# Stick-breaking sweep: one product from Pool to VectorE, and the weight products ahead of the scans

### Which function is being tuned?

```python
z = jnp.einsum('bhqd,bhkd->bhqk', qi, kf) * scale
mask = kpos[None, :] < qpos[:, None]
log_beta = jax.nn.log_sigmoid(z)
log_one_minus = jnp.where(mask, jax.nn.log_sigmoid(-z), 0.0)
tail = lax.cumsum(log_one_minus, axis=3, reverse=True) - log_one_minus
w = jnp.where(mask, jnp.exp(log_beta + tail), 0.0)
return jnp.einsum('bhqk,bhkd->bhqd', w, vf)
...
up = jnp.square(jax.nn.relu(hm @ w_up))
x = x + (up @ w_down)
```

### What does the change do?

VectorE computes the product g that Pool computed, at the start of a unit's weight products, and in each slot these come ahead of the scans of the next unit. ScalarE's wait for g goes to VectorE's counter. Pool keeps its 1 cast of a weight chunk in every fourth unit while casts are left, and waits for beta only there.

```diff
@@ ScalarE, sigmoids(u)
             if u >= 2:
                 act.wait_ge(dve_done, at['scan', u - 2])
-                act.wait_ge(pool_done, at['g', u - 2])
+                act.wait_ge(dve_done, at['g', u - 2])
@@ VectorE
         def products(u):
             t, pr, i, j, nb, s0 = UNITS[u]
             n = nb * 64
-            dve.wait_ge(pool_done, at['g', u])
-            dve.wait_ge(dve_done, at['scan', u])
+            dve.wait_ge(act_done, at['beta', u])
+            w = WQK[u % 4][:, 0:nb * 256].rearrange("p (h b two c) -> p h b two c", h=2, two=2, c=64)[:, :, :, 1, :]
+            o = OMB[u % 2][:, 0, :, 1:1 + nb * 64].rearrange("p h (b c) -> p h b c", c=64)
+            tt(w, w, o, ALU.mult, 'g', u)
+            dve.wait_ge(dve_done, at['g', u])
             for hh in range(2):
                 w = WQK[u % 4][:, hh * 2 * n:(hh + 1) * 2 * n].rearrange("p (b two c) -> p b two c", two=2, c=64)
                 r = RUN[u % 2][:, hh, 0:n].rearrange("p (b c) -> p b c", c=64).unsqueeze(2).to_broadcast([128, nb, 2, 64])
                 tt(w, w, r, ALU.mult, 'w', u, hh)
@@
         for s, pieces in enumerate(PLAN):
+            if 0 <= s - 1 < N_UNITS:
+                products(s - 1)
             if s < N_UNITS:
                 scans(s)
-            if 0 <= s - 1 < N_UNITS:
-                products(s - 1)
             for p in pieces:
                 fill(p)
@@ Pool
         for u in range(N_UNITS):
-            t, pr, i, j, nb, s0 = UNITS[u]
-            pool.wait_ge(act_done, at['beta', u])
-            w = WQK[u % 4][:, 0:nb * 256].rearrange("p (h b two c) -> p h b two c", h=2, two=2, c=64)[:, :, :, 1, :]
-            o = OMB[u % 2][:, 0, :, 1:1 + nb * 64].rearrange("p h (b c) -> p h b c", c=64)
-            t_.up(pool.tensor_tensor(out=w, in0=w, in1=o, op=ALU.mult), 'g', u)
             if u % 4 == 0 and cast < N_CHUNKS:
+                pool.wait_ge(act_done, at['beta', u])
                 round_chunk(CAST_ORDER[cast])
                 cast += 1
```

### What does the profiler show before the change?

The page is one execution under the profiler, slowest core; times in us unless marked ns, Lnnn a source line. Parts: engine busy times, 40 slices in busy tenths (PEclk is TensorE's granted clock), DMA queues, the critical chain, the costliest instruction groups (busy, mean ns, idle before and its releaser), DMA issues.

```text
span 1978.6 us, 30708 instructions; the slowest of 8 cores (1957.6 to 1978.6 us)
## 1 busy us (share of the span) xinstructions
PE 1378.7 (70%) x8300; PEld 609.8 (31%) x8300; DVE 1283.8 (65%) x2445; ACT 1063.7 (54%) x1875; POOL 402.3 (20%) x388
## 2 busy tenths in 40 slices
PE   0668787888554662777777627777776377984998
PEld 0223333433222221232233313323333133432343
DVE  4357776766666756778799758788997688132122
ACT  1303343333365666686675767868767678314432
POOL 1001011110023322233333213333332233000000
PEclk9869898999756775899999859999997599997899
DMA  9338876776559894566788634667895367563244
GB/s 143 62 40 94 91 94 81 113 113 101 118 114 175 134 139 83 98 138 130 142 171 211 142 64 105 145 133 151 194 196 122 62 122 152 166 203 85 90 145 149
DMA packets 426391, 247.82 MB, mean 125 GB/s; under 512 B 362928, under 2 KB 396720, under 8 KB 424496
## 3 DMA queue, kind: packets, MB, share of 16 engines
q1 hardware_dynamic: 406912, 202.86, 49.4%
q0 software_dynamic: 19312, 43.00, 14.5%
HBM read 192.30 MB, written 35.65 MB: 115 GB/s over the span
## 4 chain that ended last, share of the span: by engine, by line
DVE 29%; PE 27%; ACT 15%; DMA 14%; issue 13%; SPq 1%; DVEq 1%; ACTq 0%; POOL 0%; POOLq 0%
PE ps L387 27%; ACT s_BIGB L616 11%; DVE s_BIGB L818 11%; DMA s_BIGB<-s_BIGB 10%; DVE s_BIGB L1007 7%; DVE s_BIGA L818 2%; ACT L616 2%; DVE s_BIGB L827 2%; DVE s_BIGA L822 2%; DVE s_st L833 1%; DMA s_KT<-s_BIGB 1%; DMA s_BIGB<-xt 1%; SPq L1219 1%; DMA s_BIGA<-s_BIGB 1%; DVE s_BIGB L822 1%
## 5 line engine op out<-in xcount | busy, mean ns | idle before, releaser
L616 ACT ACTIVATE s_BIGB<-ps 128x512 f32<-128x512 f32 (+4 forms) x1105 | 680.5, 691 | 357.5 <-PE ps L387 222.7
L387 PE MATMUL ps<-s_BIGA 128*128 128x512 bf16 (+1 forms) x2688 | 640.2, 391 | 43.6 <-DVE s_BIGA L822 20.0
L1007 DVE TENSOR_TENSOR_SCAN s_BIGB<-s_BIGB 128x257 bf16<-128x257 f32 (+1 forms) x576 | 413.2, 760 | 234.3 <-ACT s_BIGB L616 217.0
L1146 POOL TENSOR_TENSOR s_BIGB<-s_BIGB 128x512 bf16<-128x512 bf16 (+1 forms) x288 | 346.8, 1205 | 785.1 <-ACT s_BIGB L616 785.0
L387 PE MATMUL ps<-s_BIGA,s_BIGB 128*128 128x512 bf16 x1472 | 376.7, 415 | 129.2 <-DVE s_BIGA L822 52.4
L818 DVE TENSOR_TENSOR s_BIGB<-s_BIGB 128x512 bf16<-128x512 bf16 (+3 forms) x673 | 365.3, 582 | 5.5 <-DVE s_BIGB L818 0.5
L387 PEld LDWEIGHTS ps<-s_BIGA 128*128 128x128 bf16 x2688 | 254.6, 101 | 342.9 <-issue 83.3
L387 PEld LDWEIGHTS ps<-s_BIGA,s_BIGB 128*128 128x128 bf16 x1472 | 148.5, 104 | 327.8 <-issue 194.9
L387 PE MATMUL ps<-s_BIGB,s_VV 128*64 128x128 bf16 x2176 | 128.6, 243 | 151.7 <-DMA s_BIGB<-s_BIGB 108.2
L387 PE MATMUL ps<-s_KT,s_sqT 64*128 64x512 bf16 (+1 forms) x576 | 121.6, 413 | 141.4 <-ACT s_BIGB L616 132.5
L818 DVE TENSOR_TENSOR s_BIGB<-ps,s_BIGB 128x256 f32<-128x256 f32 (+2 forms) x176 | 89.3, 541 | 176.8 <-PE ps L387 170.5
(11 more groups left out here) (78 smaller groups left out, 791.5 us busy)
## 6 DMA issues: line engine op xcount, KB each, us to landing
s_BIGA<-wbf SPq DMA_DIRECT2D x184, 512.0 KB, 4.0
wbf<-wsrc POOLq DMA_DIRECT2D x52, 512.0 KB, 10.5
s_BIGB<-xt POOLq DMA_DIRECT2D x16, 512.0 KB, 11.0
s_BIGA<-xt SPq DMA_DIRECT2D x32, 256.0 KB, 4.8
out<-s_BIGA SPq DMA_DIRECT2D x32, 256.0 KB, 3.5
s_BIGA<-win POOLq DMA_DIRECT2D x7, 1024.0 KB, 49.8
s_BIGB<-s_BIGB SPq DMA_TRANSPOSE x320, 3.3
s_BIGA<-memt SPq DMA_DIRECT2D x1, 1024.0 KB, 5.9
```

Of the source, the lines that this page charges most:

```text
L387: return pe.matmul(out, lhsT, rhs, start=start, stop=stop, skip_group_check=True)
L616: t_.up(act.activation(out=out, in_=in_, func=func, **kw), *name)
L1007: t_.up(dve.tensor_tensor_scan(out=RUN[u % 2][:, hh, 0:n + 1], data0=o[:, 0, hh, 0:n + 1], data1=o[:, 1, hh, 0:n + 1], initial=first, op0= ...
L1146: t_.up(pool.tensor_tensor(out=w, in0=w, in1=o, op=ALU.mult), 'g', u)
```

### How fast was the old version?

| | |
|---|---|
| time, median of 3 runs | 1975.7 us (1973.62 to 2017.1) |
| profiled execution | 1980.1 us, span of its slowest core 1978.6 us |
| busy over the span | PE 70%, VectorE (DVE) 65%, ScalarE (ACT) 54%, Pool 20% |
| Pool's product g | 541 to 1676 us of the span, 288 instructions |
| 1000 to 1100 us | PE 75.59 us busy, DVE 92.12, ACT 64.02, Pool 33.44, clock 0.97 |
| 1100 to 1200 us | PE 49.91 us busy, DVE 65.96, ACT 75.19, Pool 25.78, clock 0.69 |
| 1300 to 1400 us | PE 76.18 us busy, DVE 89.18, ACT 73.60, Pool 35.96, clock 0.98 |

### Faster or slower?

Run time went down by 0.51%.

The changed kernel takes 1966.76 us (median of 20 runs, 1961.31 to 2026.54) beside 1979.28 us of the kernel before (median of 20, 1971.42 to 2034.45). The ratio is 0.9949, with a 95% interval from 0.9925 to 0.9973: about 10 us faster, 0.5%. Some runs were disturbed, which is why the highest times lie so far out; the ratios leave those out, except that a mildly disturbed one is left in where the product alone was moved, so that its ratio of 1.0319 is rather too high than too low. The changed kernel's profiled execution took 1970.6 us, the span of its slowest core 1969.1 us.

A forecast was written before the change was run, and what follows sets the result against it. The prediction took VectorE, ScalarE and TensorE to limit the 288-unit sweep in turn. VectorE's work came out even and the order gained 30 us: 1976 - 30 = 1946 us, range 1908 to 1982 us.

The forecast's parts named there:

- the gain from the order: Weights leave for transposition 1.4 us earlier; of some 90 us of TensorE and ScalarE waits a third, 30 us, was counted.
- VectorE's share: In the sweep, where VectorE is the limit, its changed work was to move the time by few microseconds either way.
- VectorE's work per unit then comes out even: On VectorE, 0.70 us a unit of stretch removed, against 0.62 us for the added product and about 0.08 us of waiting.
- Pool's disturbance: Pool's 1256 ns product was said to stretch VectorE's scans and weight products by 0.70 us a unit, which the change removes.
- the wait behind the product: On VectorE the weight products wait for the added product, about 0.08 us more a unit.
- the case on the other side: Product at 0.69 us ahead of every scan, ScalarE's sigmoids waiting for it: 43 us more, 2019 us; slower by over 2%: 0.06.
- the likeliest one: The sweep's time at 1946 us: 30 us gained from the order, VectorE's work per unit even.

### Why was the prediction right in its direction and the gain a third of the forecast?

The forecast was 1946 us, 30 us faster; measured was 0.51% (0.27% to 0.75%), about 10 us. The direction and the gain from the order were right; VectorE's share, put at about nothing, was wrong and took most of that gain back.

**Main cause.** The change is two changes that pull against each other. The order alone, with the product still on Pool, took 1939.93 us (ratio 0.9824, 0.9798 to 0.9850), about 35 us faster. Moving the product to VectorE on top of it gave back about 25 us (0.9949 against 0.9824), and made in the old order it cost some 3% (ratio 1.0319; 2031.56 us in its profiled execution). The two parts don't simply add: with the product on VectorE the order gains about 3.7% (1.0319 to 0.9949), with it on Pool 1.8%.

**The gain of the order: right in size, half right in reason.** The forecast counted 30 us, a third of the 94.1 us in which TensorE and ScalarE waited for transposed weights from 760 to 1710 us. In the changed kernel these waits fell to 5.8 us on TensorE and to no row on ScalarE; with the order alone they fell to 22.3 us together, and it gained 35 us. But with the product left out altogether, so that Pool is idle, the order gained only 0.85%, some 17 us (0.9640 to 0.9555). The rest appears only with Pool's product present: with the order alone VectorE's busy time fell from 1283.8 to 1250.3 us. The forecast had no term for this part, so that 30 us came near 35 was partly luck. Nor does the fall of these waits by itself show a gain: with the product moved in the old order TensorE's fell too, from 66.7 to 2.9 us, and that kernel is slower.

**The step that failed: "VectorE's work per unit then comes out even".** The forecast priced Pool's disturbance at 0.70 us a unit. It took the means of single instructions (796 and 618 ns) and subtracted pairs by the clock (1.40 and 0.73 us). Neighbours on VectorE overlap in the records, so two scans with a mean of 736 ns end 1.40 us after the first began, and some 0.19 us of the 0.70 was that overlap (2 x 0.736 + 2 x 0.422 - 1.40 - 0.73). Like against like, the busy sums of the scans and products of the 256 full units are 549.2 us without the product, 676.4 us with it on Pool in the old order, 647.5 us with it on Pool in the new order, and 722.0 us with it on VectorE. So the disturbance was 0.50 us a unit (0.52 against the old order without the product, 542.9 us). The product on VectorE cost 0.68 us, where the forecast had 0.62. So the move adds 0.18 us a unit to VectorE's work, where the forecast had 0.08 us less before the wait behind the product. Against the new order, in which Pool disturbs for 0.38 us only, it adds 0.30 us, less the 0.20 us a unit in which VectorE there stood still for Pool's product. Together with the late release of the next paragraph this is what took some 25 us back, where the forecast counted a few microseconds either way.

**The step that was left out of the sum: the buffer's release.** ScalarE's sigmoids of unit u need g of unit u - 2, because both use one buffer of 1 - beta. On Pool g ran as soon as beta was there. On VectorE, at the start of the next slot, it stands behind the whole fill of the slot in which its unit was scanned. The forecast named this wait in the case on the other side and gave it no share in the likeliest one. ScalarE's wait for VectorE's products rose from 3.8 to 121.2 us, while its wait for scans (50.6 us) went. With g computed right behind the scans, ahead of the fill, and nothing else changed, the kernel took 1956.71 us (0.9899, 0.9880 to 0.9917): this part is worth some 10 us. The remaining 15 us to the order alone (0.9899 against 0.9824) are what is left over: VectorE's longer work, and the rest of ScalarE's wait for the product (still 86.4 us), which no run parts. In the old order the same wait is worse, as g then stands behind the scans of the next unit too: ScalarE stood 207.3 us for it.

**VectorE's limit.** The forecast took the engines to limit the sweep in turn, and a few microseconds either way from VectorE's work. With the product left out the kernel took 1890.02 us, 3.4% or some 68 us less than with it right behind the scans on VectorE. Against the 173 us that the product added to VectorE's busy sum (722.0 - 549.2) that is 0.4. It is an estimate, and rather an upper one, of how much of a microsecond of VectorE's work in the sweep reaches the end, as the product's removal also ended ScalarE's wait for it.

**What the disturbance is.** Around 1388 us of the kernel with the order alone a Pool product starts 0.08 us ahead of a pair of scans, and the pair takes 2.21 us instead of 1.40:

```profile
1388.11 1.09 POOL L1146 TENSOR_TENSOR s_BIGB<-s_BIGB 128x512 bf16<-128x512 bf16 x1 [1.29 <-ACT s_BIGB L616]
1388.19 2.21 DVE L1007 TENSOR_TENSOR_SCAN s_BIGB<-s_BIGB 128x257 bf16<-128x257 f32 x2
```

The Trainium skill, SBUF — State Buffer, section "SBUF: two separate sides", states that a VectorE instruction with two SBUF inputs and a reading GpSimd instruction exclude each other for a whole instruction, whichever starts first. The trace agrees in the main: shut out from 1388.19 until the Pool product ended at 1389.20, the pair would have lost 1.01 us, and it lost 0.81. The Trainium skill, VectorE: DVE Perf Modes, section "The perf-mode tier table", gives a two-input product in f32 the basic rate and one in bf16 twice that. The traces agree: the f32 product took 0.69 us and two bf16 products 0.73 us. The product g, bf16 by f32, took 0.67 us alone, near the f32 rate (the row below, of the kernel with g right behind the scans):

```profile
1060.75 0.67 DVE L818 TENSOR_TENSOR s_BIGB<-s_BIGB 128x512 bf16<-128x512 bf16 x1
```

### What carries over to other kernels?

Where a change does two things, price and try them apart: here one half gained 35 us and the other gave back 25. When work moves from an idle engine to a busy one, ask what buffer it frees and what now stands ahead of it in that engine's queue; the late release cost 10 us in one order, and in the other the whole move cost some 3%. And compare like with like: busy sums of the same group in two stretches or kernels, never a mean of single, overlapping instructions with a pair's time by the clock.

### What did the runs show of the hardware that was not expected?

- Which VectorE instruction pays for a Pool product is set by the order. In the old order the bf16 products did (612 ns against 422 undisturbed, scans 792 against 736); in the new one the scans did (899 against 736, products 449 against 422). The sum fell from 0.50 to 0.38 us a unit.
- Pool's work is not free for VectorE, but it was cheaper than the same work done there: 0.38 to 0.50 us a unit in stretched instructions (in the new order 0.58 us with VectorE's waits for Pool) against 0.68 us, although Pool itself needs 1256 ns for it.
